# Moving two of the 64 quarter chunks of the memory's keys and values from the scan stage into the state-space loop

### What does this kernel compute?

```python
def memory_kv(mem, p):                      # keys and values of the prompt's memory, 256 rows
    mn = rmsnorm(mem, p['norm_mem_w'])
    k = mn @ p['xa_wk']                     # 256 x 2048 by 2048 x 2048
    v = mn @ p['xa_wv']
    return k, v                             # both are outputs, too

# s5_branch: h = associative scan over the tokens, 32 tiles; y = C h
# ssd_chunked: Mamba-2 over the prompt, two chunks of 128 tokens
def ssd_recurrent(x, dt, a, bmat, cmat, h0):        # the 8 samples, one state each
    def step(h, inp):
        xt, dtt, bt, ct = inp
        h = h * exp(dtt * a)[..., None, None] + einsum('bhp,bhn->bhpn', xt * dtt[..., None], bt)
        return h, einsum('bhpn,bhn->bhp', h, ct)
```

### What was edited?

Two chunks leave the end of the scan stage; every chunk in the state-space stage then carries a number that is lower by two up to turn 0. Turns 1 and 5 run two chunks instead of one, and ScalarE copies slabs 13 and 14 one turn earlier in its own order.

```diff
--- before.py
+++ after.py
@@ -911,7 +911,7 @@
         angle_ready, half_ready, cos_ready = (signal(s) for s in ("angle_sum_ready", "half_angle_ready", "cosine_ready"))
         NT = 32
 
-        S5_CHUNKS, KV_SLABS, TWO_BANKS = 50, 16, 12
+        S5_CHUNKS, KV_SLABS, TWO_BANKS = 48, 16, 12
 
         def kv_bank(s):
             return s % 2 if s < TWO_BANKS else 0
@@ -1007,8 +1007,6 @@
                             outputs(p - 1)
                         if c == 1 and p < NT // 2 - 1:
                             inputs(p + 1)
-                for j in range(48, S5_CHUNKS):
-                    kv_chunk(pe, j)
                 outputs(NT // 2 - 1)
 
                 pe.wait_ge(state_copied.sem, state_copied.at(4 * NT))
@@ -1320,6 +1318,8 @@
                 kv_chunk(pe, S5_CHUNKS + 3)
                 states(1)
 
+                TURN_CHUNKS = ((52,), (53, 54), (55,), (56,), (57,), (58, 59), (60,), (61,))
+
                 def bc_rows(b):
 
                     if b >= 2:
@@ -1338,20 +1338,21 @@
                         row_decay(n + 2)
                     if n >= 2:
                         bc_rows(n - 2)
-                    kv_chunk(pe, S5_CHUNKS + 4 + n)
+                    for j in TURN_CHUNKS[n]:
+                        kv_chunk(pe, j)
 
                 pe.wait_ge(st_taken.sem, st_taken.at(4))
                 pe.wait_ge(spread_taken.sem, spread_taken.at(1))
                 for k in range(8):
                     if k == 4:
-                        kv_chunk(pe, S5_CHUNKS + 12)
+                        kv_chunk(pe, 62)
                         pe.wait_ge(fin_taken.sem, fin_taken.at(1))
                     mm = nc.tensor.transpose(ps[:, 1, (k % 4) * P:(k % 4 + 1) * P], fin[:, k * P:(k + 1) * P],
                                              ident[:, :])
                     if k % 4 == 3:
                         mm.then_inc(fin_tr.sem, fin_tr.up())
                 bc_rows(6)
-                kv_chunk(pe, S5_CHUNKS + 13)
+                kv_chunk(pe, 63)
 
                 pe.wait_ge(gelu_ready.sem, gelu_ready.at(8))
                 pe.wait_ge(*loaded(G["glu"][0]))
@@ -1512,11 +1513,11 @@
                             act.wait_ge(m_ready.sem, m_ready.at(n - 1))
                         nc.scalar.activation(rowexp[:, n % 2, :], ps[:, 4 + n % 2, :], ACT.Exp).then_inc(seg_exp.sem, seg_exp.up())
                     nc.scalar.activation(seg[:, n % 2, :], seg[:, n % 2, :], ACT.Exp).then_inc(seg_exp.sem, seg_exp.up())
-                    if n == 7:
+                    if n == 6:
                         take_kv(act, 14)
                     if n >= 2:
                         decay_carried(n - 2)
-                    if n == 3:
+                    if n == 2:
                         take_kv(act, 13)
                 decay_carried(6)
                 decay_carried(7)
```

### What did one profiled run look like?

One profiled execution on the slowest core, in us unless ns is written; L12 is line 12 of the kernel. 1 busy time (PEld: TensorE's weight loads), 2 busy tenths in 40 slices (PEclk: granted clock), 3 DMA queues, 4 the chain that ended last, 5 costly groups with the idle time before them and its releaser, 6 DMA issues. The chain is left out here.

```text
span 1618.4 us, 20722 instructions
## 1 busy us (share of the span) xinstructions
PE 1524.0 (94%) x8124; PEld 1070.3 (66%) x8124; DVE 685.3 (42%) x1828; ACT 386.7 (24%) x1009; POOL 66.4 (4%) x114
## 2 busy tenths in 40 slices
PE   6999999999988888999999699979999999999996
PEld 4888887777777776888887377754454455445433
DVE  3536419999945641000344201131434343434336
ACT  3111104444422321110112101132222122222213
POOL 1110010000000000110000000010000000000001
PEclk9999999999999899999999899979999999999998
DMA  9744433443442566444675865427999999999992
GB/s 260 224 154 150 155 114 106 160 131 118 152 135 73 182 208 208 149 136 132 220 248 208 312 186 179 184 84 293 405 401 382 402 402 400 383 402 402 389 415 80
DMA packets 203567, 377.24 MB, mean 233 GB/s; under 512 B 25059, under 2 KB 158479, under 8 KB 178498
## 3 DMA queue, kind: packets, MB, share of 16 engines
q1 hardware_dynamic: 198810, 371.67, 63.0%
q10 hardware_dynamic: 4664, 4.28, 0.8%
HBM read 364.49 MB, written 11.54 MB: 232 GB/s over the span
## 5 line engine op out<-in xcount | busy, mean ns | idle before, releaser
L931 PE MATMUL ps<-ring,M 128*128 128x256 f32 x1024 | 235.2, 386 | 1.6 <-ACT M L944 1.6
L2425 PE MATMUL ps<-ring,M 128*64 128x512 f32 x1024 | 223.3, 594 | 0.4 <-ACT M L2586 0.4
L931 PEld LDWEIGHTS ps<-ring,M 128*128 128x128 f32 x1024 | 193.2, 193 | 38.4 <-issue 13.6
L647 PE MATMUL ps<-X,ring 128*128 128x264 f32 x896 | 203.9, 388 | 0.0
L647 PEld LDWEIGHTS ps<-X,ring 128*128 128x128 f32 x896 | 169.9, 191 | 29.1 <-issue 0.4
L2425 PEld LDWEIGHTS ps<-ring,M 128*64 128x64 f32 x1024 | 72.1, 137 | 137.8 <-issue 137.0
L317 PE MATMUL ps<-SH,ring 128*128 128x264 f32 x512 | 116.3, 391 | 6.4 <-PEq L1538 6.4
L1839 PE MATMUL ps<-X,ring 128*128 128x264 f32 x512 | 117.7, 386 | 1.6 <-PEq L1589 1.6
L2278 PE MATMUL ps<-X,ring 128*128 128x264 f32 x512 | 118.7, 392 | 0.0
L2483 PE MATMUL ps<-SH,M 128*64 128x512 f32 x512 | 113.4, 595 | 1.3 <-DVE XT L2863 1.3
L317 PEld LDWEIGHTS ps<-SH,ring 128*128 128x128 f32 x512 | 98.7, 193 | 24.0 <-issue 6.8
(11 more groups left out here) (481 smaller groups left out, 1640.9 us busy)
## 6 DMA issues: line engine op xcount, KB each, us to landing
SH<-in_moe_w_down SPq DMA_DIRECT2D x32, 2048.0 KB, 12.1
ring<-in_moe_w_gate SPq DMA_DIRECT2D x64, 1024.0 KB, 12.3
ring<-in_moe_w_up SPq DMA_DIRECT2D x64, 1024.0 KB, 14.3
ring<-in_w_in SPq DMA_DIRECT2D x14, 2048.0 KB, 8.7
ring<-in_xa_wk SPq DMA_DIRECT2D x8, 2048.0 KB, 8.9
ring<-in_xa_wv SPq DMA_DIRECT2D x8, 2048.0 KB, 9.0
ring<-in_w_out SPq DMA_DIRECT2D x8, 2048.0 KB, 8.1
ring<-in_xa_wq SPq DMA_DIRECT2D x8, 2048.0 KB, 8.1
```

The lines of the kernel that those rows point to most:

```text
L647: mm = nc.tensor.matmul(ps[:, n % 4, 0:T], w[:, d, o * P:(o + 1) * P], xn[:, d, :], start=(d == 0), stop=(d == KB - 1))
L931: mm = nc.tensor.matmul(ps[:, kv_bank(s), a * 256:(a + 1) * 256], memT[:, k, a * P:(a + 1) * P], w[:, k, :], start=(k == 0), stop=(k == KB ...
L2425: mm = nc.tensor.matmul(ps[64 * e:64 * e + 64, 0, :], xg[:, p % 3, k, e, :], gate_up_unit(e, half)[:, :, k % 8, :], start=(k == 0), stop=( ...
```

### How fast was the old version?

| what | value |
|---|---|
| time, median of 3 runs | 1618.68 us (1617.59 to 1621.19) |
| profiled execution, span | 1618.4 us |
| TensorE busy | 1524.0 us, 94% of the span |
| VectorE busy | 685.3 us, 42% |
| ScalarE busy | 386.7 us, 24% |
| mean granted TensorE clock | 0.976 |
| chunks of keys and values (matmuls of L931) | 235.2 us in 1024 instructions, 16 for a chunk |

### What was expected?

TensorE was taken to bound the scan stage's end, and a ring through TensorE, VectorE and ScalarE the state-space turns. Terms -7.0 - 0.6 + 2.1 + 1.6 + 0.7 + 1.0 = -2.2 us gave 1616.4 us, range 1613.8 to 1618.8.

### What happened to the run time?

The edit hardly moved the run time (+0.45%).

The changed kernel takes 1626.82 us (median; 1626.13 to 1627.28), the kernel before 1619.8 us (1617.59 to 1621.19) beside it: ratio 1.0045, 95% interval 1.003 to 1.0059. It is slower by about 7 us, where 2 us less was forecast. The profiled executions have spans of 1624.3 and 1618.4 us, 5.9 us apart.

What follows compares the result with a forecast made beforehand.

Steps and rivals of the forecast that it cites:

- Taking two chunks away ends that stage 2 x 3.52 = 7.0 us earlier; DMA is far from full there: End of the scan stage: TensorE bounds it, so two chunks fewer save 7.0 us, which should reach the kernel's end.
- The state-space stage gives back 4.8 us: State-space stage: losses of 2.1, 1.6, 0.7 and 1.0 us, less a gain of 0.6, as only TensorE's gaps absorb chunks.
- losses of 2.1 and 1.6 for the second chunks in turns 1 and 5: State-space turns 1 and 5: a second chunk of 3.5 us each against TensorE gaps of 1.33 and 1.81.
- 0.7 and 1.0 for the two copies: ScalarE: slab 13's copy precedes an exponential and mask, 0.7 us lost; slab 14's precedes sample 4's scaling, about 1.0 lost.
- a gain of 0.6 at its start: State-space start: third filler chunk is spared a 1.63 us wait for slab 12's copy; that copy's later place returns about 1.0.
- The forecast's own differences: Turns 1 and 5: 3.5 us per added chunk against gaps of 1.33 and 1.81, given as 2.1 and 1.6 lost.
- The strongest way to a slower end: State-space stage: two ScalarE waits cost some 4 us each, stage gives back over 10, kernel about 1622; slower had chance 0.10.

### Why was the prediction wrong?

The main cause of the measured 0.45% is that the two chunks of 3.52 us bought only 2.67 us where they were taken away, and cost 8.09 us where they were put. The forecast had 7.0 and 4.8 us for these two, so it missed by 4.3 us at the scan's end and by 3.3 us in the state-space stage. The first miss is a load of 2 MB that holds up the stores with which the scan stage ends. The second is in part ScalarE's two copies and in part TensorE's clock. With the load moved behind the stores and the copies put back, the moved chunks make the kernel faster: 0.9973 of the kernel before (0.9962 to 0.9984).

- **"Taking two chunks away ends that stage 2 x 3.52 = 7.0 us earlier; DMA is far from full there": wrong, and the costlier step.** TensorE did finish earlier, and VectorE's idle time before the last outputs fell from 11.00 to 4.10 us, but the stage ends with four small stores, and these now go out 2.5 us behind a load of 2 MB (the last slab's weights), which takes some 9 us. They needed 6.51 us from the last issue instead of 2.28. With the load moved behind them it was 2.26, the next stage came 4.26 us sooner, and the kernel fell to 1.0001 of the kernel before. Cutting the two chunks from the kernel before without adding them anywhere moved the next stage by 3.0 us of 6.2 and left the time at 0.9997 (0.9988 to 1.0006). That DMA is far from full holds as a mean alone: its share was 0.42 over the last four chunks, but 0.83 in the 6 us from 456 on. The trace before also had both issue times, 455.97 for the load and 465.41 for the first store; 7 us taken from the second put it inside the load. The Trainium skill ("DMA: Bandwidth & Descriptors", section "Queues, rings and completion order") says that SyncE has one ring on each DMA engine, and that descriptors on it are consumed in ring order; the 6.51 and 2.26 us agree with that. They do not show that the common queue is the reason: a store of 256 KB that ScalarE issued on its own queue 0.88 us behind the same load took 6.8 us to land, and 2.1 with the load moved.
- **The state-space stage gives back 4.8 us (losses of 2.1 and 1.6 for the second chunks in turns 1 and 5, of 0.7 and 1.0 for the two copies, less a gain of 0.6 at its start): right in kind, too small; 8.09 measured.** The second chunk in turn 1 cost 2.06, and slab 13's copy ahead of an exponential lengthened turn 2 by 0.83. Turn 6, where slab 14's copy stands ahead of sample 4's scaling, was 1.17 longer, but that this is near the forecast 1.0 is luck: the gap at its end grew by 2.82 us, from 0.77 to 3.59, while its matmuls took 1.65 us less at a clock of 1.00 instead of 0.79. Putting both copies back in ScalarE's order took the gap of TensorE ahead of turn 3 from 2.79 to 1.97 us and that ahead of turn 7 from 3.59 to 1.91, shortened turn 6 by 1.69 us, and brought the kernel to 1.0004 of the kernel before. What was mis-sized most: turn 5 cost 2.90 instead of 1.6, and the stretch behind the loop 1.65 where nothing was forecast. Both ran at a lower clock (0.76 against 0.83, 0.89 against 1.00); in the run with the load moved, turn 5 took 9.96 us at 1.00 with the same two chunks, no longer than the 10.03 before the change. The gain of 0.6 was 0.13, as 0.55 us less idle time met 0.42 us more busy time at a lower clock. The forecast's own differences, 3.5 less 1.33 and less 1.81, are 2.2 and 1.7; its sum should have been -2.0 us.
- **The clock was left out of the sum.** The windows of the trace before already had 0.79 to 0.83 in turns 3 to 6 and 1.00 around them. In this loop a gap costs its own length, and often the matmuls behind it run slower: in the trace before, eight matmuls of row decays took 1.16 us in turn 2 and 2.08 in turn 3. VectorE's segments wait for the row decays, so such matmuls lengthen the turn.
- **"The strongest way to a slower end" was right in direction only.** It gave 1622 us, and laid all of it on ScalarE's two copies at some 4 us each. Putting them back shortened turns 2 and 6 by 0.83 and 1.69 us; the stores behind the load were not seen.

What stays open: each of the two edits took about 7 us off by the ratios (1.0045 to 1.0001 and to 1.0004), 5.4 and 5.6 by the medians, but the trace shows 4.3 us of the first at the stage's start and some 2.5 of the second in the gaps of turns 2 and 6. The rest is the clock, or the scatter of the clock between executions. With the load moved, seven executions at a mean clock of 0.975 or 0.976 took 1620.9 to 1622.3 us, and four at 0.978 or 0.979 took 1617.3 to 1620.0. No run held the clock fixed, so that share is argued from single traces and not shown by itself.

### What carries over to other kernels?

Before work is taken away ahead of a stage's end, list what else must happen before that end, with issue times: if a large load goes out shortly ahead of small stores, ending sooner only moves the stores into the load. When filler work is moved between turns, look where its result is copied out: on an engine with one queue, a copy that waits for late filler holds everything behind it, so it belongs behind the work of the coming turns and not ahead of it. Read shares of DMA and clock in stretches as short as the term that rests on them.

### What did the runs show of the hardware?

- One load of 2 MB in flight, issued by SyncE, slowed the stores of two engines: SyncE's four small ones needed 6.51 us from the last issue instead of 2.26, and ScalarE's store of 256 KB, on its own queue, took 6.8 us to land instead of 2.1.
- In turns of 8 to 13 us with one gap of 1.8 to 2.6 us ahead of each, TensorE's granted clock averaged 0.76 to 0.83 (turns 3 to 6 of the kernel before, turns 4 and 5 of the changed one). In the changed kernel, the stretch from 536.78 to 542.31 us, behind a gap of 2.57 us, was granted 0.50, which is 1.2 of 2.4 GHz.
- The same gap isn't always followed by a fall: behind a gap of 2.57 us turn 5 took 12.93 us at 0.76 in one trace and 9.96 at 1.00 in another, with the same instructions.
- The same instructions can take another time in another trace: with only the scan's end cut short, the untouched state-space stage was 119.51 us long instead of 117.33. Whether its earlier start or the execution made the difference is not shown.
